# Prompt attention in steps of four heads with plain transposes, and strips and a bf16 spread in the mLSTM stage

**Profiler page.** One profiled execution on the slowest core, in us unless ns is written; L12 is line 12 of the kernel. 1 busy time (PEld: TensorE's weight loads), 2 busy tenths in 40 slices (PEclk: granted clock), 3 DMA queues, 4 the chain that ended last, 5 costly groups with the idle time before them and its releaser, 6 DMA issues.

```text
span 2087.0 us, 29582 instructions
## 1 busy us (share of the span) xinstructions
PE 1807.8 (87%) x11381; PEld 1608.7 (77%) x11382; DVE 910.8 (44%) x1710; ACT 705.6 (34%) x1271; POOL 439.1 (21%) x241
## 2 busy tenths in 40 slices
PE   5999899999999799999999957999897388988880
PEld 4888898897998799887778747999897376777760
DVE  5422222222222001445555544243424478788966
ACT  4322122222122122333333323221213166667752
POOL 3001101101002000000000022000004278888752
PEclk9999999999999999999999958999999699999995
DMA  5033502503504423152222144344114188889956
GB/s 169 13 90 77 113 21 76 113 21 82 108 21 89 96 81 112 46 169 93 71 67 76 64 149 156 97 124 155 54 71 154 55 289 310 315 320 333 325 185 253
DMA packets 147568, 272.10 MB, mean 130 GB/s; under 512 B 44124, under 2 KB 114076, under 8 KB 134060
## 3 DMA queue, kind: packets, MB, share of 16 engines
q1 hardware_dynamic: 111792, 210.68, 30.7%
q0 software_dynamic: 16736, 40.14, 7.2%
q10 hardware_dynamic: 18912, 19.47, 3.1%
HBM read 223.14 MB, written 65.38 MB: 138 GB/s over the span
## 4 chain that ended last, share of the span: by engine, by line
PE 66%; DVE 12%; ACT 7%; issue 7%; DMA 3%; DVEq 3%; SPq 1%; another core or an unknown queue 1%; POOL 1%; POOLq 0%; ACTq 0%
PE pb L769 13%; PE pb L770 13%; PE pb L771 13%; PE pb L960 4%; DVE dl L2232 3%; ACT Pm L1411 2%; PE pw L769 2%; PE pw L876 2%; PE pw L770 2%; PE pw L771 2%; ACT dh L1264 2%; DVEq L2239 1%; PE pq L849 1%; PE pw L865 1%; PE pq L993 1%
## 5 line engine op out<-in xcount | busy, mean ns | idle before, releaser
L769 PE MATMUL pb<-whi,aTl 128*128 128x256 f32 (+1 forms) x1296 | 378.1, 292 | 22.0 <-ACT zo L1264 13.1
L770 PE MATMUL pb<-wlo,aTh 128*128 128x256 f32 (+1 forms) x1296 | 368.0, 284 | 0.0
L771 PE MATMUL pb<-whi,aTh 128*128 128x256 f32 (+1 forms) x1296 | 366.1, 283 | 0.0
L769 PEld LDWEIGHTS pb<-whi,aTl 128*128 128x128 f32 (+1 forms) x1296 | 235.3, 182 | 37.9 <-issue 21.0
L769 PE MATMUL pb<-aTh,wlo 128*128 128x352 f32 x720 | 239.0, 332 | 27.5 <-issue 14.5
L771 PEld LDWEIGHTS pb<-whi,aTh 128*128 128x128 f32 (+1 forms) x1296 | 236.2, 182 | 1.0
L770 PEld LDWEIGHTS pb<-wlo,aTh 128*128 128x128 f32 (+1 forms) x1296 | 235.0, 181 | 2.0
L771 PE MATMUL pb<-aTh,whi 128*128 128x352 f32 x720 | 235.8, 328 | 0.0
L770 PE MATMUL pb<-aTl,whi 128*128 128x352 f32 x720 | 235.8, 327 | 0.0
L1635 DVE TENSOR_TENSOR wlo<-stage,whi 128x2048 fp32r<-128x2048 f32 x34 | 77.7, 2286 | 225.0 <-ACT whi L1264 224.7
L769 PEld LDWEIGHTS pb<-aTh,wlo 128*128 128x128 f32 x720 | 139.3, 193 | 26.7 <-issue 23.7
(11 more groups left out here) (397 smaller groups left out, 3617.6 us busy)
## 6 DMA issues: line engine op xcount, KB each, us to landing
stage<-in_w_in SPq DMA_DIRECT2D x30, 1024.0 KB, 5.8
raw<-in_w_gate_e SPq DMA_DIRECT2D x19, 1024.0 KB, 7.0
raw<-in_w_up_e SPq DMA_DIRECT2D x19, 1024.0 KB, 7.9
raw<-in_w_down_e SPq DMA_DIRECT2D x19, 1024.0 KB, 7.3
stage<-in_w_gate_e SPq DMA_DIRECT2D x13, 1024.0 KB, 5.8
stage<-in_w_up_e SPq DMA_DIRECT2D x13, 1024.0 KB, 8.7
stage<-in_w_down_e SPq DMA_DIRECT2D x13, 1024.0 KB, 7.6
zt_scratch<-zo ACTq DMA_DIRECT2D x80, 128.0 KB, 1.7
```

The costliest lines, as they stand in the source:

```text
L769: pe.matmul(out, ll, rh, start=first, stop=False)
L770: pe.matmul(out, lh, rl, start=False, stop=False)
L771: return pe.matmul(out, lh, rh, start=False, stop=last)
```

**Timings so far.**

| what | value |
|---|---|
| time, median of 3 (lowest to highest) | 2082.3 us (2077.96 to 2087.96) |
| profiled execution: its time, its span | 2088.7 us, 2087.0 us |
| granted TensorE clock, mean over the span | 0.942 |
| TensorE matmul busy | 1807.8 us (87%) |
| VectorE busy | 910.8 us (44%) |
| ScalarE busy | 705.6 us (34%) |
| chain that ended last: TensorE's share | 66% |
| chain: VectorE, ScalarE, issue, DMA | 12%, 7%, 7%, 3% |

**Task.**

```python
# mLSTM, per head, in chunks of 128 tokens (the sample group is a ninth chunk with 8 own states)
dmat = jnp.exp(dlog - mt[..., None])
s = jnp.einsum('bhld,bhsd->bhls', qc, kc) * dmat
num = jnp.einsum('bhls,bhsd->bhld', s, vc) + sc[..., None] * jnp.einsum('bhld,bhde->bhle', qc, c)
kw = kc * ws[..., None]
c_new = wc[..., None, None] * c + jnp.einsum('bhsd,bhse->bhde', kw, vc)
# prompt attention, window 128, 16 heads, 4 key/value heads
s = jnp.where(mask, s, -jnp.inf)
m = jnp.maximum(jnp.max(s, axis=-1), sink)
p = jnp.exp(s - m[..., None])
den = jnp.sum(p, axis=-1) + jnp.exp(sink - m)
probs = p / den[..., None]
o = jnp.einsum('...kgqs,...skd->...qkgd', probs, v)
```

**Patch.** The core of the diff; index arithmetic of semaphores, constants and allocations are left out.

- mLSTM: in the sample chunk the products with the eight states are written to four strips of 32 output rows (4 states at a time), scaled per strip and summed by a matmul with `fold`; the rank updates of the eight states take their 32 input rows from four strips, which needs v and the weighted keys repeated on all 128 partitions (`spread_v`, the extra columns of `kT`). They run in four steps of four states by half a state in place of eight steps of one state.
- mLSTM: the row of stabilisers is held as three bf16 parts, and `ones3` spreads it in one bf16 matmul.
- The buffers `zo`, from which the projected columns are stored, are six in place of two.
- Attention: a step takes four heads; the exponentials stay in `Sm`, VectorE multiplies them by the reciprocals, and TensorE transposes them with the identity instead of multiplying by a diagonal. The products with V are made per step of four heads.

```diff
@@ -135,26 +136,26 @@
...
-            zo = [a1(f"zo{i}", [128, CW]) for i in range(2)]
+            zo = [a1(f"zo{i}", [128, CW]) for i in range(6)]
...
@@ -822,58 +837,83 @@
...
-                pe.matmul(b[0:n, 128:128 + n], ones4[:, 0:n], nmh[:, tok(c)], start=True, stop=False)
+                pe.matmul(b[0:n, 128:128 + n], ones3[:, 0:n], nmh[:, tok(c)], start=True, stop=False)
...
                     pe.wait_ge(ld_s, h * 160 + 160)
-                    for b in range(NB):
+                    for u in range(2):
                         for d in range(2):
-                            mm = pe.matmul(qc, qTm[:, d, b, :], sC[:, b, d, :],
-                                           start=(b == 0 and d == 0), stop=(b == NB - 1 and d == 1))
+                            for j in range(4):
+                                mm = pe.matmul(pq[32 * j:32 * j + 32, 1, 0:MD + 1], qTm[:, d, 4 * u + j, :],
+                                               sC[:, 4 * u + j, d, :],
+                                               start=(u == 0 and d == 0), stop=(u == 1 and d == 1))
                 mm.then_inc(m_qc, 1)
...
+                    pe.wait_ge(v_ev, h + 1)
                     pe.sem_inc(carry[0], 1)
-                pe.matmul(pq[0:n, 0, 0:MD + 1], stm[c % 2][0:n, 0:n], v1[0:n, c, :],
-                          start=True, stop=True).then_inc(m_nu, 1)
+                mm = pe.matmul(pq[0:n, 0, 0:MD + 1], stm[c % 2][0:n, 0:n], v1[0:n, c, :],
+                               start=True, stop=(c < NT - 1))
                 if c == NT - 1:
-                    return
+                    pe.wait_ge(m_t1, M(h, c))
+                    mm = pe.matmul(pq[0:n, 0, 0:MD + 1], C("fold"), t1[:, :], start=False, stop=True)
+                mm.then_inc(m_nu, 1)
...
+            def spread_v(h):
+                pe.wait_ge(z_ev, h * 30 + (G_M + 12 + 9))
+                pe.wait_ge(m_st, M(h, NPT - 1))
+                pe.wait_ge(m_kw, K(h, NPT - 1))
+                pe.matmul(AB[1][:, 0:MD + 1], C("spread", TS), v1[0:TS, NT - 1, :], start=True, stop=True
+                          ).then_inc(v_sp, 1)
+            def sample_states(h, s):
+                u, d = s // 2, s % 2
+                if s == 0:
                     pe.wait_ge(m_kb, h + 2)
                     pe.wait_ge(m_ce, K(h, NPT - 1))
-                pe.wait_ge(u_sc, K(h, b - 1))
-                for d in range(2):
-                    mm = pe.matmul(pw[:, d, 0:MD + 1], kwb[:, b, d * 128:(d + 1) * 128], v1[0:TS, NT - 1, :],
+                    pe.wait_ge(m_st, M(h, NT - 1))
+                    pe.wait_ge(v_ev, h + 1)
+                else:
+                    pe.wait_ge(u_sc, US(h, s - 1))
+                for j in range(4):
+                    g = slice(32 * j, 32 * j + 32)
+                    mm = pe.matmul(SB4[j][:, 0:MD + 1], kwb[g, u, d * 128:(d + 1) * 128], v1[g, NT - 1, :],
                                    start=True, stop=True)
                 mm.then_inc(u_cu, 1)
...
@@ -926,11 +966,16 @@
...
+                        against_v1(h, j - 1)
+                        new_state(h, j - 1)
                     if j == 9:
-                        s2(h, 8)
-                    if j >= 10:
-                        s3(h, j - 10)
+                        against_c(h, 8)
+                        spread_v(h)
+                    if j == 10:
+                        against_v1(h, 8)
+                    if 10 <= j < 14:
+                        sample_states(h, j - 10)
...
@@ -961,46 +1006,56 @@
...
-            def scores(n, u):
-                gp, j = u // 4, u % 4
-                if n + u:
-                    pe.wait_ge(a_m, AU(n, u - 1))
-                for e in range(2):
-                    lo = e * AD
-                    mm = pe.matmul(pw[:, e, 0:256], qTs[lo:lo + AD, gp * 4 + j, :], kTs[lo:lo + AD, gp, :],
-                                   start=True, stop=True)
+            def scores(n, p):
+                gp = p // 2
+                if n + p:
+                    pe.wait_ge(a_m, AP_(n, p - 1))
+                for v in range(2):
+                    for e in range(2):
+                        lo = e * AD
+                        mm = pe.matmul(pw[:, e, v * 256:(v + 1) * 256], qTs[lo:lo + AD, gp * 4 + 2 * (p % 2) + v, :],
+                                       kTs[lo:lo + AD, gp, :], start=True, stop=True)
                 mm.then_inc(a_s, 1)
-            def probs_t(n, u):
-                pe.wait_ge(a_d, AU(n, u))
-                if AU(n, u) > 2:
-                    pe.wait_ge(a_pc, AU(n, u - 2))
-                for e in range(2):
-                    for half in range(2):
-                        mm = pe.matmul(AB[u % 2][:, (2 * e + half) * 128:(2 * e + half + 1) * 128],
-                                       Pm[u % 2][:, e, half * 128:(half + 1) * 128], dg[u % 2][:, e, :],
-                                       start=True, stop=True)
+            def probs_t(n, p):
+                pe.wait_ge(a_d, AP_(n, p))
+                if n + p:
+                    pe.wait_ge(a_pc, AP_(n, p - 1))
+                for v in range(2):
+                    for e in range(2):
+                        for half in range(2):
+                            mm = pe.transpose(AB[v][:, (2 * e + half) * 128:(2 * e + half + 1) * 128],
+                                              Sm[p % 2][:, 2 * e + v, half * 128:(half + 1) * 128], ident)
                 mm.then_inc(a_pt, 1)
-            def against_v(n, gp):
-                pe.wait_ge(a_pc, AU(n, 4 * gp + 3))
-                if n:
+            def against_v(n, p):
+                gp = p // 2
+                pe.wait_ge(a_pc, AP_(n, p))
+                if n and p % 2 == 0:
                     pe.wait_ge(a_oe, AG_(n - 1, gp))
                 blocks = [n - 1, n] if n else [0]
                 for m in blocks:
                     for e in range(2):
                         v0 = ZV + (2 * gp + e) * AD
-                        mm = pe.matmul(pq[e * AD:(e + 1) * AD, gp, :], X[m % 3][:, v0:v0 + AD],
-                                       PTs[gp][:, 2 * e + m % 2, :, :].rearrange("p j t -> p (j t)"),
+                        mm = pe.matmul(pq[e * AD:(e + 1) * AD, gp, p % 2 * 256:(p % 2 + 1) * 256],
+                                       X[m % 3][:, v0:v0 + AD],
+                                       PTs[p % 2][:, 2 * e + m % 2, :, :].rearrange("p j t -> p (j t)"),
                                        start=(m == blocks[0]), stop=(m == n))
                 mm.then_inc(a_pv, 1)
+            def block_end(n):
+                against_v(n, 3)
+                pe.wait_ge(z_mm, G_G + 6 * n + 6)
+                pe.sem_inc(w_use, 1)
             for n in range(NPT):
-                filler(n, 0, 12)
+                filler(n, 0, 14)
+                if n:
+                    block_end(n - 1)
...
@@ -1008,23 +1063,24 @@
...
                 pe.wait_ge(X_ev, n + 1)
-                for u in range(10):
-                    if u < 8:
-                        scores(n, u)
-                    filler(n, 30 + 12 * u, 42 + 12 * u)
-                    if 1 <= u <= 8:
-                        probs_t(n, u - 1)
-                    if u in (5, 9):
-                        against_v(n, u // 4 - 1)
-                pe.wait_ge(z_mm, G_G + 6 * n + 6)
-                pe.sem_inc(w_use, 1)
+                for p in range(4):
+                    scores(n, p)
+                    filler(n, 30 + 26 * p, 56 + 26 * p)
+                    if p >= 1:
+                        probs_t(n, p - 1)
+                    if p >= 2:
+                        against_v(n, p - 2)
+                filler(n, 134, FILL)
+                probs_t(n, 3)
+                against_v(n, 2)
+            block_end(NPT - 1)
...
@@ -1363,30 +1423,34 @@
...
+                        act.wait_ge(v_sp, h + 1)
+                        copy(v1[:, NT - 1, :], AB[1][:, 0:MD + 1]).then_inc(v_ev, 1)
...
@@ -1401,20 +1465,18 @@
...
-            def exps(n, u):
-                act.wait_ge(a_m, AU(n, u))
-                if AU(n, u) > 2:
-                    act.wait_ge(a_pt, AU(n, u - 2))
-                gp, j = u // 4, u % 4
+            def exps(n, p):
+                act.wait_ge(a_m, AP_(n, p))
+                gp, j = p // 2, 2 * (p % 2)
                 for e in range(2):
-                    h = 8 * gp + 4 * e + j
-                    act.activation(Pm[u % 2][:, e, :], Sm[u % 2][:, e, :], ACT.Exp, bias=nmx[:, h:h + 1],
-                                   accum_out=den[:, h:h + 1])
-                two = slice(8 * gp + j, 8 * gp + 8, 4)
-                act.activation(es[:, two], sdf[:, two], ACT.Exp).then_inc(a_e, 1)
+                    for v in range(2):
+                        h = 8 * gp + 4 * e + j + v
+                        x = Sm[p % 2][:, 2 * e + v, :]
+                        act.activation(x, x, ACT.Exp, bias=nmx[:, h:h + 1], accum_out=den[:, h:h + 1])
+                act.activation(quad(es, p), quad(sdf, p), ACT.Exp).then_inc(a_e, 1)
...
@@ -1733,11 +1797,20 @@
```

(170 more changed lines are left out.)

114 lines of the change are left out of this document (53 added, 61 removed).

**After the run.** The edit saved 3.2% of the run time.

| | before | after |
|---|---|---|
| median (lowest to highest) | 2081.58 us (2077.96 to 2087.96) | 2013.71 us (2009.35 to 2021.79) |
| span of the profiled execution | 2087.0 us | 2013.1 us |
| granted TensorE clock, mean over the span | 0.942 | 0.932 |
| TensorE matmul busy | 1807.8 us | 1700.9 us |

The ratio is 0.9675, with a 95% interval of 0.9636 to 0.9714: 68 us less in the medians. Matmul busy time fell by 107 us, so a good part of what TensorE was spared turned into waiting.

A forecast was written before the change was run, and what follows sets the result against it. The prediction took TensorE to bound the kernel wherever the change acts. Savings of 32 us in the mLSTM heads, 8 us from the output buffers and 34 us in attention summed to 74 us, giving 2008 us, range 1975 to 2048.

The forecast's parts named there:

- TensorE as the bound: Whole kernel: TensorE sets the time wherever the change acts, so shortening its stream shortens the run; faster by over 0.5%: 0.93.
- The attention term: Attention stage: net 4.3 us saved per block, 34 us over eight blocks.
- The transposes: Attention: eight plain transposes, 0.87 us, serve four heads where eight passes, 0.91 us, served two; 3.8 us saved per block.
- Half as many hand-overs: Attention: half as many hand-overs save perhaps 1.5 us per block.
- The charge of 1 us per block: Attention: narrower products with V and a wait for the last step's division cost about 1 us per block.
- The strips: mLSTM sample queries against the states: four array strips take some 0.6 of serial time, 7.07 to about 4.2 us per head.
- The state update: mLSTM: sixteen matmuls gain the same as the sample queries against the states, together 5.7 us per head.
- the bf16 spread: mLSTM: the stabiliser's fp32 spread, 0.48 us per chunk, becomes one bf16 pass, saving about 3 us per head.
- The sum of 32 us for the heads: mLSTM stage: 8 us less per head shortens the run by 32 us over four heads.
- The six buffers: After the last mLSTM head: six output buffers instead of two hide part of the 18.93 us store, saving 8 us.
- The way to the slower side: Attention: four heads' work in series, TensorE waiting, 13 us steps instead of about 7.5, ending about 2184 us; slower: 0.03.

**Why the prediction came out right, and what in it was wrong.**

**The main cause.** The change saves 68 us (ratio 0.9675), and most of it comes from the attention stage: with that part alone the kernel took 2034.1 us against 2090.4 us, and a block of 128 tokens went from 44.9 to 38.3 us. The mLSTM part spared TensorE 14 us per head, but the loop of heads hardly shortened, from 150 to 152 us per head to 150 us, because the same part made two small-element stores go out before a head's last store of gate columns, and TensorE then stood for 16.6 us instead of 3.3 us at the start of the next head. With these two stores issued behind the head's output stores, and nothing else changed, the kernel took 1972.0 us (ratio 0.943), that wait 4.0 us and a head 137 us.

**TensorE as the bound: right.** The argument was that TensorE was busy 42.18 of 45 us in an attention block and 149.04 of 151 us in a head stretch, with VectorE at 23.76 us in the block. In the block it held: TensorE is now busy 37.53 of 38.31 us. In the heads it held only inside the loop's body; at the seam between two heads TensorE came to wait for something else. The stretch quoted, from 522 us on, begins where the wait at a seam is all but over (519.46 to 522.22 us) and holds no other, so the forecast looked at no seam.

**The attention term: right in kind, too small.** 4.3 us per block were forecast, 6.6 us came. The transposes saved what was expected: eight took 0.87 us where the eight passes of the diagonal product took 0.91 us, for twice the heads, 3.8 us per block. Half as many hand-overs were to give 1.5 us. The charge of 1 us per block for narrower products with V and a wait for the last division failed: the products cost 4 x 1.01 us instead of 2 x 1.87 us, 0.3 us more, while TensorE's time without work in the block fell from 2.8 us (45.00 less 42.18) to 0.8 us. The other 1.1 us of the 6.6 us is matmul time that these rows do not divide further. The chain over one block after the change shows it, with only one place, of 3.6 us, where VectorE stands on it:

```profile
1041.47 1.01 PE pq L1040 x8
1042.48 1.07 PE pw L1016 x8
1043.55 4.36 PE pb L1005 x26
1047.91 0.89 PE pb L1027 x8
1048.80 0.02 issue
1048.82 1.29 DVE PTs L1983 x2
1050.11 0.60 DVE wlo L1996
...
1051.11 1.24 DVE Sm L1975
1052.34 0.04 issue
1052.39 1.09 PE pb L1027 x8
```

TensorE itself stood idle there for only 0.78 us, since it had filler and another product to run meanwhile.

**The strips: undersized, by a row at the lower clock.** The forecast held that strips take 0.6 of the serial time: eight strip passes of the sample scores took 1.10 us, and eight times 0.22 us, the price of a pass in the queries against the states, is 1.76 us. So 7.07 us were to become 4.2 us. They became 1.88 us, 0.27 of the serial time: four strips of 32 output rows ran nearly side by side. "TensorEngine Tiling (Array Packing)" of the Trainium skill, under "Theoretical Speedup", gives up to four times for a dimension of 32 or less; the trace agrees, with 3.8 times (7.07 over 1.88). The forecast's factor failed because its two rows did not run at the same clock. These are the windows of both before the change (busy us and instructions of each engine; third from the end the granted clock), and the chain's piece for the last of the sample scores' strips:

```profile
628.84:635.91 7.07, 7.07 (x33) 3.41 (x34) 0.87 (x1) 0.38 (x1) 0.54 (x1) 1.00 0.42 60
1201.38:1203.00 1.62, 1.62 (x24) 1.01 (x28) 0.00 (x0) 0.00 (x0) 0.00 (x0) 0.50 0.10 25
```
```profile
1204.47 0.43 PE pb L1047 x7
```

The 7.07 us ran at a granted clock of 1.00. The 1.10 us ran at 0.50 (the lower level, 1.2 GHz), after TensorE had stood idle for 1.9 us. From 1204.45 to 1205.05 us the clock was 1.00 again, and there seven strip passes took 0.43 us, 0.28 of the 1.54 us that seven passes at 0.22 us would take; by that factor 7.07 us become 2.0 us (an estimate), close to what was measured.

The state update, which was to gain 2.9 us, gained twice that: eight steps of 1.06 us became four of 0.65 us (338.77 to the next token group's matmul at 339.42). With the bf16 spread (0.46 us per chunk, as chunks now come every 5.81 us instead of 6.27 us) a head has 14 us less work (145.57 to 131.40 us busy), where 8 us were forecast.

**That this would shorten the heads: wrong.** This is the step that failed. The sum of 32 us for the heads took every microsecond off TensorE's stream as a microsecond off the run. It did not ask what the earlier end of the sample states would start, and against what that would run. The stores of the states' normaliser column, 2048 elements of 4 bytes per head, went out 6.75 us ahead of the head's last gate store (output-gate columns, by ScalarE) instead of 2.85 us after it. From 352 to 362 us only 75 packets moved, ScalarE's issue of that store took 6.74 us instead of 0.34 us, and TensorE stood for 16.6 us at the start of the next head instead of 3.3 us. That is 13 us given back per head of the 14 us won. The clock adds little to it: the first 4.4 us after the long wait ran at a granted clock of 0.50 (the lower level, 1.2 GHz), and with the stores moved the 4.5 us after the wait of 4.0 us also had only 0.62 on the mean.

**The six buffers: their 8 us did not come.** TensorE's wait for the eviction into these buffers after the last head was 13.1 us before and 13.3 us after; the store on the chain there was 18.93 us and is 22.36 us. With the column stores moved, the store on the chain there even took 26.99 us, yet TensorE's wait for these buffers fell to 3.5 us. That wait after the last head (total, times, longest), after the change and with the column stores moved:

```profile
PE pb L784 <- ACT zo L1320: 13.3, 4, 11.1
```
```profile
PE pb L784 <- ACT zo L1320: 3.5, 4, 1.1
```

A wait of 4.4 us without a releaser came in its place, and the stretch from the last head's queries against the states to attention became 5.0 us shorter (201.8 to 196.8 us). So the wait that the buffers were to shorten did shorten once the column stores went out later; no run has two buffers with the stores moved, so it is not shown how much of it the buffers did. With two buffers and all else as in the change the heads took 149 us, so the buffers were not the cause of the wait at the seam either.

**How the sum held.** The forecast was 34 us in attention, 32 us in the heads and 8 us from the buffers, 74 us in all; measured by the traces were 50 us in attention and 14 us in all that precedes it, 10 us of them behind the last head's queries against the states, and the medians fell by 68 us. Two errors of opposite sign met: the right total is luck, and no support for the forecast's split.

**The way to the slower side** (four heads' maximum, exponentials, division and transposes in series, a step of 13 us) did not come about: the steps finished behind the interleaved projection, and a step of four heads comes every 7.3 us (1036.25 to 1043.55).

**Left open.** What TensorE waits for at the seam between two heads is not shown by the profile, which has no releaser for it. Its loop of heads ends there, so the loading of its next instructions behind the same transfers would fit, but no run isolates it. Nor is it shown whether the 4-byte size, the number of elements or the place in GpSimd's queue makes these stores so obstructive. "DMA: Bandwidth & Descriptors" of the Trainium skill, under "Specifications", says that transfers below 512 bytes are done as read-modify-write; no run here changes the size alone. Of the 74 us between the two profiled spans about 10 us lie behind the attention stage, where next to nothing was changed; the profiled execution of before took 2088.7 us, 7 us over the median, and that of after 2014.8 us, 1 us over it.

**What to carry to other kernels.**

When a stage gets faster, list the transfers that its results start, and look at what will now be queued behind them: here stores of some 8 KB cost nearly all of the matmul time that was saved in a head. In this kernel stores of single elements did their least harm behind the head's output stores, ahead of a stretch in which few transfers were under way. A right total can hide two wrong terms, so compare the stages one by one, and then ask of each stage that kept its length where its saved work went. Before one row prices another, look at the granted clock of both: a strip row at 0.50 set beside a serial row at 1.00 made four strips look more than twice as dear as they came out.

**What was not expected of the hardware.**

Two stores of together 2048 elements of 4 bytes went with a standstill of about 10 us in the transfers of other queues: 75 packets in the 10 us, gate stores of 128 KB landing after 21.3 us where the median is 1.8 us. Between two heads the same stores cost nothing visible when they were issued 7.6 us after the last gate store (344.15 to 351.73 us): the issue of that store took 0.34 us in place of 6.74 us. Behind the last head, issued at 625.10 us into a stretch with stores and a load of 1 MB under way, they went with the same again: only 91 packets moved from 634 to 640 us, and stores of 128 KB landed after 19 to 23 us. At the turn of the loop of heads TensorE stands for 3.3 to 4.0 us even so, with no releaser in the profile. Four strips of 32 output rows ran 3.8 times as fast as the same passes in series, and the strips of the sample scores took 1.10 us for eight passes at a granted clock of 0.50 and 0.43 us for seven at 1.00.
